# Conditioning sums as rows through DRAM, and a compressed branch with block positions stationary, in a two-layer decoder trunk

## What was changed

The first shift and scale are now made on TensorE: the condition stands in column 0 of a 32-column stationary block, four products write the four quarters of a 2048-wide row to partitions 0, 32, 64 and 96 of one bank, and small products turn that row into columns. For the other conditioning weights, VectorE still accumulates pieces; 48 of the 80 are now handled ahead of attention, the other 32 in it. Their sums over partitions are likewise taken as rows (`reduce_rows`), stored to DRAM (`ada_rows`), and read back as columns (shifts and scales) or broadcast over partitions (gates). The hidden layer of the compressed branch has the positions stationary and the weights moving, its position term is a product of its own (`posr`), and the sum of both is turned back. The 48 gate columns are appended to the values product of `kwvw`. Loads are reordered: x comes first, the output projection's weights are loaded during attention, and experts 1 to 3 after the stores of the tokens. Weights that are multiplied by columns from DRAM have the row order (p k).

```diff
...
+        plan("row", "D", [7])
+        plan("ada0", "D")
+        plan("hT0", "ADA", [4, 5, 6])
+        plan("hT0b", "DADAD")
+        plan("kcvc", "AAAA")
+        plan("ksvs", "AAAAAA")
+        plan("row0", "D", [4])
+        plan("kwvw", "AAAAAA")
+        plan("posr", "A")
+        plan("hid", "A")
+        plan("row1", "D", [5])
+        plan("hidT", "A")
+        plan("cmp", "AA")
+        plan("row2", "D", [6])
...
-                plan("ada0", "D")
-                plan("hT0", "ADADADAD")
-                plan("kcvc", "ADAD")
-                plan("ksvs", "ADADAD")
-                plan("kwvw", "ADADAD")
-                plan("gl", "A")
-                plan("hid", "AAAA")
-                plan("glT", "A")
-                plan("cmp", "DD")
-                plan("rest", "DAAAA")
...
-                if i == NT - 1 and layer == 0:
-                    plan("next", "DAAAA")
+                if layer == 0 and i == NT - 1:
+                    plan("row3", "D", [5])
+                    plan("row4", "D", [6])
...
         def late_buffer(j):
-            return ring[:, 1, (j % DEEP) * PIECE:(j % DEEP + 1) * PIECE]
+            if j < EARLY:
+                s, o = ((2, 4608), (0, 4096), (0, 5120), (1, 4096), (1, 5120))[j % DEEP]
+                return ring[:, s, o:o + PIECE]
+            b = (j - EARLY) % DEEP_LATER
+            return ring[:, 1, PART + b * PIECE:PART + (b + 1) * PIECE]
...
+            def pieces(first, last):
+                for j in range(first, last):
+                    if j >= EARLY + DEEP_LATER:
+                        sp.wait_ge(late_done, j - DEEP_LATER + 1)
+                    elif j >= EARLY:
+                        sp.wait_ge(product, stage["hid"][0] + 1)
+                        sp.wait_ge(late_done, EARLY)
+                    elif j >= DEEP:
+                        sp.wait_ge(late_done, j - DEEP + 1)
+                    of, k, o = late(j)
+                    done, _ = late_arrival(j)
+                    sp.dma_start(late_buffer(j), t["ada_w"][of, k * P:(k + 1) * P, o:o + PIECE]).then_inc(done, 16)
...
+            sp.dma_start(relb[0:BUCKETS, :], t["rel_bias"]).then_inc(rel_ready, 16)
+            sp.dma_start(OH, t["buckets"]).then_inc(oh_in, 16)
+            sp.dma_start(X[:, :, :], t["x"].rearrange("o (i p) n -> p (o i) n", p=P)).then_inc(x_in, 16)
+            ada_item(0, None)
+            sp.wait_ge(prep, 1)
+            bias_rows((0, 0), BB[:, 0, :])
+            bias_rows(CHUNKS[0], rows_of(0))
+            bias_rows(CHUNKS[1], rows_of(1))
+            ada_item(1, None)
+            ada_item(2, None)
+            projection("kcvc", None)
+            pieces(0, 1)
+            projection("ksvs", [(ada_used, 1)])
+            pieces(1, 3)
+            sp.wait_ge(ada_used, 2)
+            pieces(3, 5)
+            projection("kwvw", used(["row"]))
+            pieces(5, 12)
+            matrix("w1k", t["cmp_k_w1"][0], None)
+            pieces(12, 24)
+            sp.wait_ge(product, stage["ada0"][-1] + 1)
+            bias_rows(CHUNKS[2], rows_of(2))
+            matrix("w1v", t["cmp_v_w1"][0], used(["ksvs"]))
+            pieces(24, 42)
...
+                    pieces(42, EARLY)
...
+                        if u == 24:
+                            matrix("wo0.0", t["nsa_w_out"][0][:, 0:512], used(["hid"]) + [(late_done, EARLY)])
+                            load("wo0.1a", ring[:, 0, 4096:6144].rearrange("p (k n) -> p k n", k=4),
+                                 t["nsa_w_out"][0][0:512, 512:1024].rearrange("(k p) n -> p k n", p=P))
+                            load("wo0.1b", ring[:, 2, 4096:6144].rearrange("p (k n) -> p k n", k=4),
+                                 t["nsa_w_out"][0][512:1024, 512:1024].rearrange("(k p) n -> p k n", p=P))
...
+            def gate_rows(layer):
+                c = 3 * layer
+                for sub, (c, o) in enumerate(((c, 0), (c + 1, D))):
+                    sp.dma_start(G[:, layer, sub, :], ada_rows[c:c + 1, o:o + D].to_broadcast([P, D])).then_inc(gates_in, 16)
...
+            for n in (2, 3):
+                first_expert(0, n)
+            wait_evacuated(sp, "row4")
+            for c in (3, 4):
+                sp.dma_start(ada_rows[c:c + 1, :].rearrange("o (j n) -> (o j) n", j=4), rows_of(c)[0:P:32, :]).then_inc(rows_later, 16)
+            sp.wait_ge(rows_out, 48)
+            sp.wait_ge(rows_later, 32)
+            for r, c, o in ((0, 2, 0), (1, 2, D), (2, 3, D), (3, 4, 0)):
+                sp.dma_start(adaC[:, 1, r, :], ada_rows[c, o:o + D].rearrange("(p k) -> p k", p=P)).then_inc(cols_in[1], 16)
+            gate_rows(1)
             norm_params(1)
             expert_loads(0)
             general(0)
             answers_back(0)
-            matrix("wkv", t["shared_w_kv"], None)
+            load("wkv", slot("wkv")[:, 0:KD * 512].rearrange("p (k n) -> p k n", k=KD),
...
+            def store_rows(c):
+                wait_evacuated(pool, f"row{c}")
+                pool.dma_start(ada_rows[c:c + 1, :].rearrange("o (j n) -> (o j) n", j=4), rows_of(c)[0:P:32, :])\
+                    .then_inc(rows_out, 16)
+            def column(r, c, o):
+                pool.wait_ge(rows_out, 16 * (c + 1))
+                pool.dma_start(adaC[:, 0, r, :], ada_rows[c, o:o + D].rearrange("(p k) -> p k", p=P)).then_inc(cols_in[0], 16)
...
+            def ada_rows_of(j, lhs, rhs, start, stop):
+                for n in range(4):
+                    last = mm(bank(j)[32 * n:32 * n + 32, :], lhs, rhs[:, n * 512:(n + 1) * 512], start, stop)
+                return last
...
+            def reduce_rows(c):
+                j, = stage[f"row{c}"]
                 wait_bank(pe, j)
...
-                    mm(bank(j)[:, :], ones[:, :], sums_of[:, o:o + 512], True, True).then_inc(product, 1)
...
+            def first_ada(q):
+                j, = stage["row"]
+                wait_item(pe, f"ada{q}")
+                w = slot(f"ada{q}")[:, 0:CHUNK[q] * PART].rearrange("p (k n) -> p k n", k=CHUNK[q])
+                for kk in range(CHUNK[q]):
+                    k = sum(CHUNK[:q]) + kk
+                    last = ada_rows_of(j, cond32[:, k, :], w[:, kk, :], k == 0, k == KD - 1)
+                return last
...
+            first_ada(2).then_inc(product, 1)
+            j, = stage["ada0"]
+            wait_bank(pe, j)
+            wait_evacuated(pe, "row")
+            for c in range(4):
+                last = mm(bank(j)[:, 4 * c:4 * c + 4], BB[:, 0, c * P:(c + 1) * P], ident[:, 0:P:32], True, True)
+            last.then_inc(product, 1)
...
+            by_columns(stage["kcvc"], as_matrix("kcvc"), (0, P, 2 * P, 3 * P), HT, [*stage["hT0"], *stage["hT0b"]])
             for name in ("ksvs", "kwvw"):
                 wait_item(pe, name)
-                by_columns(stage[name][0:2], as_matrix(name), (0, P), HT)
-                by_tokens(stage[name][2:], as_matrix(name), KVW, KVW, HT)
-            pe.wait_ge(gl_in, 16)
-            j, = stage["gl"]
+                by_columns(stage[name][0:2], as_matrix(name, 512 if name == "ksvs" else WIDE), (0, P), HT)
+                by_tokens(stage[name][2:], as_matrix(name), KVW, KVW, HT) if name == "ksvs" else \
+                    by_tokens(stage[name][2:], as_matrix(name, WIDE), KVW, KVW + 3 * NH, HT)
+                if name == "ksvs":
+                    reduce_rows(0)
...
+            pe.wait_ge(pos_zero, 1)
+            for b, name in enumerate(("w1k", "w1v")):
+                wait_item(pe, name)
...
             last.then_inc(product, 1)
             wait_evacuated(pe, "kcvc")
-            pe.wait_ge(pos_ready, 2)
-            js = iter(stage["hid"])
-            for name, src in (("w1k", KC2), ("w1v", VC2)):
-                wait_item(pe, name)
-                for m in range(2):
-                    j = next(js)
-                    wait_bank(pe, j)
-                    for k in range(CK):
-                        last = mm(bank(j)[:, 0:(NG + 1) * NC], as_matrix(name, 256, CK)[:, k, m * P:(m + 1) * P],
...
+            for b, (name, src) in enumerate((("w1k", KC2), ("w1v", VC2))):
+                w1 = as_matrix(name, 256, CK)
+                blocks_of = src.rearrange("p g u -> p (g u)")
+                for k in range(CK):
+                    last = mm(bank(j)[:, b * 256:(b + 1) * 256], blocks_of[:, k:k + 8 * (P - 1) + 1:8], w1[:, k, :],
+                              k == 0, k == CK - 1)
             last.then_inc(product, 1)
+            reduce_rows(1)
+            j, = stage["hidT"]
+            wait_bank(pe, j)
+            wait_evacuated(pe, "posr")
             wait_evacuated(pe, "hid")
+            for n in range(4):
+                cols = slice(n * P, (n + 1) * P)
+                mm(bank(j)[:, cols], pos_rows[:, cols], add_rows, True, False)
+                last = mm(bank(j)[:, cols], hidden_rows[:, cols], ident[:, :], False, True)
+            last.then_inc(product, 1)
+            wait_evacuated(pe, "hidT")
             j, jv = stage["cmp"]
...
+            reduce_rows(2)
...
```

(82 more changed lines are left out.)

359 lines of the change are left out of this document (179 added, 180 removed).

## What the kernel has to compute

```python
cond = jax.nn.silu(c)
for layer in range(DEPTH):                       # 2
    ada = cond @ ada_w[layer] + ada_b[layer]     # 1024 x 6144 weights
    sh_a, sc_a, g_a, sh_f, sc_f, g_f = jnp.split(ada, 6, axis=-1)
    h = modulate(x, sh_a, sc_a)                  # x * (1 + scale) + shift
    ...                                          # nsa_mixer, or swa_sink_mixer
    x = layer_norm(ALPHA * x + (1.0 + g_a)[:, None, :] * mix, ln_g[layer, 0], ln_b[layer, 0])
    h = modulate(x, sh_f, sc_f)
    ffn = grouped_moe(h, router_w, router_b, moe_w_gate[layer], moe_w_up[layer], moe_w_down[layer])
    x = layer_norm(ALPHA * x + (1.0 + g_f)[:, None, :] * ffn, ln_g[layer, 1], ln_b[layer, 1])

def nsa_mixer(h, w_in, ...):
    q, kc, vc, ksl, vsl, kw, vw, gl = jnp.split(h @ w_in, NSA_SPLITS, axis=-1)
    gates = jax.nn.sigmoid(gl)                   # 48 columns
    k_cmp = compress_blocks(kc, k_pos, k_w1, k_w2)
    v_cmp = compress_blocks(vc, v_pos, v_w1, v_w2)
    ...

def compress_blocks(k, pos, w1, w2):             # 4 groups, 31 blocks of 32 x 64
    chunks = k.reshape(B, G, S // CMP_STRIDE, CMP_STRIDE, dk)
    blocks = jnp.concatenate([chunks[:, :, :-1], chunks[:, :, 1:]], axis=3) + pos
    blocks = blocks.reshape(B, G, S // CMP_STRIDE - 1, CMP_LEN * dk)
    return jax.nn.gelu(blocks @ w1) @ w2         # w1: 2048 x 256, w2: 256 x 64
```

## The kernel as it stood

| what | before |
|---|---|
| time, median of 3 runs | 1212.88 us (1212.68 to 1215.54) |
| the profiled execution's own time | 1214.63 us |
| its span | 1212.9 us |
| TensorE matmul busy | 1001.0 us (83%) |
| TensorE weight load busy | 528.7 us (44%) |
| VectorE busy | 542.0 us (45%) |
| ScalarE busy | 269.3 us (22%) |
| GpSimd busy | 284.6 us (23%) |
| DMA | 232.63 MB, mean 192 GB/s |
| mean granted TensorE clock | 0.899 of full speed |

### Profiler output for the unedited kernel

The page is one execution under the profiler, slowest core; times in us unless marked ns, Lnnn a source line. Parts: engine busy times, 40 slices in busy tenths (PEclk is TensorE's granted clock), DMA queues, the critical chain, the costliest instruction groups (busy, mean ns, idle before and its releaser), DMA issues.

```text
span 1212.9 us, 16235 instructions
## 1 busy us (share of the span) xinstructions
PE 1001.0 (83%) x6265; PEld 528.7 (44%) x6265; DVE 542.0 (45%) x1325; ACT 269.3 (22%) x764; POOL 284.6 (23%) x303
## 2 busy tenths in 40 slices
PE   4799997989897889992999981799999954999940
PEld 3646663555554464481333321454554442333310
DVE  4311203787878942527132326404453555222227
ACT  1111002444444520020121210114451011121200
POOL 4000111352535730101112113005461111112113
PEclk9999998989898979975999995799999966999975
DMA  8942106565665643037599938001046071899832
GB/s 327 388 143 70 36 3 241 158 224 191 220 194 179 223 158 121 0 150 289 215 358 400 411 115 301 1 32 56 18 157 243 0 312 49 312 386 410 339 122 119
DMA packets 66279, 232.63 MB, mean 192 GB/s; under 512 B 7082, under 2 KB 21506, under 8 KB 52850
## 3 DMA queue, kind: packets, MB, share of 16 engines
q1 hardware_dynamic: 57270, 207.69, 46.6%
q0 software_dynamic: 8928, 23.84, 5.3%
HBM read 220.95 MB, written 25.23 MB: 203 GB/s over the span
## 4 chain that ended last, share of the span: by engine, by line
PE 75%; DVE 12%; issue 5%; DMA 3%; POOL 3%; ACT 2%; SPq 0%; DVEq 0%; POOLq 0%; ACTq 0%
PE ps L791 67%; PE ps L949 4%; PE ps L1074 2%; DVE ring L1529 2%; DVE WORK L1566 2%; DVE O L1716 1%; DMA HT<-answers 1%; DMA ring<-in_ada_w 1%; POOL mv L714 1%; DVE XT L1434 1%; PE ps L1016 1%; ACT WORK L1315 1%; PE ps L1110 1%; DVE stats L1806 1%; DMA answers<-WORK,slot_rows 1%
## 5 line engine op out<-in xcount | busy, mean ns | idle before, releaser
L791 PE MATMUL ps<-ring,HT 128*32 128x512 f32 (+1 forms) x1856 | 288.0, 584 | 7.4 <-ACT HT L1356 4.7
L791 PE MATMUL ps<-HT,ring 128*128 128x512 f32 x384 | 180.2, 611 | 9.5 <-ACT G L1303 5.3
L701 POOL TENSOR_SCALAR WORK<-WORK,small,GT 128x128 f32<-128x128 f32 (+3 forms) x128 | 116.2, 917 | 157.3 <-DVE small L1574 156.9
L791 PEld LDWEIGHTS ps<-ring,HT 128*32 128x32 f32 (+1 forms) x1856 | 93.1, 116 | 137.3 <-issue 130.2
L1315 ACT ACTIVATE WORK<-WORK,mins 128x128 f32<-128x128 f32 (+5 forms) x192 | 101.2, 528 | 159.0 <-DVE mins L1566 159.0
L791 PEld LDWEIGHTS ps<-HT,ring 128*128 128x128 f32 x384 | 69.2, 191 | 95.3 <-issue 92.9
L1529 DVE SCALAR_TENSOR_TENSOR ring<-ring,cond 128x1024 f32<-128x1024 f32 x80 | 105.9, 1339 | 0.0
L949 PE MATMUL ps<-ident,WORK 128*128 128x128 f32 x432 | 69.9, 292 | 32.3 <-ACT G L1327 29.1
L791 PE MATMUL ps<-KTV,HT 128*32 128x512 f32 x576 | 87.6, 606 | 1.9 <-ACT HT L1356 1.9
L949 PEld LDWEIGHTS ps<-ident,WORK 128*128 128x128 f32 x432 | 52.8, 149 | 80.2 <-issue 60.0
L791 PE MATMUL ps<-ring,O 128*128 128x512 f32 x192 | 83.7, 593 | 0.7 <-ACT O L1338 0.7
(11 more groups left out here) (213 smaller groups left out, 1128.3 us busy)
## 6 DMA issues: line engine op xcount, KB each, us to landing
ring<-in_ada_w SPq DMA_DIRECT2D x80, 512.0 KB, 4.2
ring<-in_moe_w_gate SPq DMA_DIRECT2D x24, 1024.0 KB, 8.7
ring<-in_moe_w_up SPq DMA_DIRECT2D x24, 1024.0 KB, 11.3
ring<-in_moe_w_down SPq DMA_DIRECT2D x24, 1024.0 KB, 9.5
KTV<-in_moe_w_gate SPq DMA_DIRECT2D x8, 1024.0 KB, 11.0
KTV<-in_moe_w_up SPq DMA_DIRECT2D x8, 1024.0 KB, 13.6
KTV<-in_moe_w_down SPq DMA_DIRECT2D x8, 1024.0 KB, 11.8
ring<-in_ada_w SPq DMA_DIRECT2D x2, 3072.0 KB, 12.8
```

Of the source, the lines that this page charges most:

```text
L701: ins = nc.gpsimd.tensor_scalar(p, p, inverse[:, u % 4, a:a + 1], GT[:, i, g:g + 1], ALU.mult, ALU.mult)
L791: return nc.tensor.matmul(out, lhsT, rhs, start=start, stop=stop)
```

## A guess before measuring

The prediction saw the front phase bound by data arrival, VectorE sums, then almost unbroken TensorE, and attention's longer units by TensorE. Its terms: 1213 - 32 (front) - 15 (attention) - 23 (after attention) = 1143 us, range 1122 to 1166 us.

## Measured

New time over old: 0.9479, so faster.

The changed kernel takes 1149.85 us (median of 4 runs, 1146.46 to 1151.56) against 1212.78 us in the same comparison: ratio 0.9479, interval 0.9454 to 0.9504, 62.9 us less. The forecast was 1143 us, 1122 to 1166. The profiled execution has a span of 1147.1 us against 1212.9 us, 65.8 us less. Three first instructions of TensorE cut both traces into stages, and so show where that went.

The account below looks back on a forecast made before the run.

Parts of the forecast that it names:

- The first sums on TensorE, and the projections' start at 38 us: Front phase: first sums as 64 32-column products, about 10 us mostly while weights arrive; projections start near 38 us, 14 us earlier.
- The hidden layer: Compressed branch before attention: 32 products of 256 columns replace 64, about 15 us; with position term and gates, 18 us less.
- VectorE's relief in attention: Attention: 48 of 80 late pieces move ahead, 64 us of VectorE work; part of TensorE's idle time returns, 15 us.
- Behind attention: After attention: two groups of row products replace one-column and ones-products; last normalization exposed for some 3 us; 23 us less.
- The feared other side: Early pieces starve hidden weights, DRAM round trips hold up attention and modulation, expert weights arrive late: 1225 us; slower given 0.04.

## Afterwards

### Why the forecast of 1143 us held, and where a step of it missed

The change made the kernel 62.9 us faster by the medians, 1212.78 to 1149.85 us, because it took work out of three places where TensorE or VectorE was the limit: 21.6 us ahead of attention (17.0 of them by the compressed branch's hidden layer), 22.1 us in it, and 24.1 us between it and the experts. These are from the two traces, whose spans differ by 65.8 us, 1212.9 and 1147.1 us; behind them the new kernel has 1.9 us more, which lies within the spread of other traces of the same code. The forecast, 70 us in all, named these three places, and put the first at 32, the second at 15 and the third at 23 us. That the total came within 7 us is in part luck: 10.4 us too much in the first place and 7.1 us too little in the second largely cancel.

**The first sums on TensorE, and the projections' start at 38 us: this step missed.** The step said that TensorE forms the sums while the weights arrive, so that the projections start 14 us before their old 52.0 us. They started at 47.4 us. TensorE waited 5.1 us for the first conditioning weights, which lie behind x in the new order of loads, then worked without a gap from 22.0 to 42.9 us through those products and the compressed-bias products between them, at a granted clock of 0.67 from 30 to 40 us. The forecast had counted about 10 us of conditioning products and hidden most of them; it had not put the bias products (7.7 us in that gapless stretch) in the same queue, and it had no fall of the clock in it, although the old kernel ran that stretch at 1.00. The conditioning products took 13.1 us; with all bias products ahead of them, at a clock of 1.00, the same 64 records took 9.7 us. With x loaded behind the weights the projections start 5.0 us earlier and the whole stage ends 5.0 us earlier, so this much is load order. With all bias products ahead of the conditioning products the start moves by 2.7 us and the clock stays at 1.00, but 1.3 us of that is lost again, since VectorE then waits for early pieces, whose loads are issued later. Five traces with the same front start the projections at 46.6 to 51.4 us, the later the lower the clock was between 40 and 50 us (0.88 to 0.59), so a good part of the 2.7 us can be clock. Both together were not tried, so how the rest of the 9 us is shared stays open.

The Trainium skill, "TensorE: Matmul & The Clock Gate", section "What's actually happening", says that the engine's default state is the throttled one and that activity releases it. The traces here do not bear that out at the start: the clock shows as 1.00 in the first 20 us, where TensorE is busy for 3.3 and 5.4 us of each ten, and falls where it works without a gap. 0.67 of 2.4 GHz over 10 us is a mean, with part of the stretch at each of the two levels, 1.2 and 2.4 GHz. Ahead of the fall TensorE had waited 5.1 us and then run conditioning products and 5.2 us of 16-column bias products. A long wait is not what it takes: with x behind the weights the waits were 1.3 and 0.4 us, and the clock fell to 0.66 all the same, while with the bias products first the waits were 2.9 and 2.6 us and it stayed at 1.00. All six traces in which the two kinds alternate show the fall; why they do was not tested.

**The hidden layer: right, for a reason that the forecast had not seen.** It said that 32 products of 256 columns take about 15 us where 64 took 36.3, and that with position term, turning back and shorter gates 18 us are saved. The two new groups took 15.9 us, and the stretch from the gates' product (now the position term) to the first query product went from 47.2 to 26.5 us. Less 2.6 us for the 48 wider columns and 1.1 us for a row reduction ahead of it, that is 17.0 us. With the weights stationary again the same layer took 30.3 us. In that run, a record moving 128 columns with a stride of 8 elements took 237 ns, and one moving 124 adjacent columns on loads of the same weights 114 ns. So the old layer was slow because its moving operand was strided: 1.85 ns a column against 0.92. 155 columns at 1.85 ns make 287 ns; a record of the old kernel took 284. In the new layer the strided operand is the stationary one; its loads take 336 ns instead of 209, largely beside the products, which cost 249 ns for 256 columns. The Trainium skill, "SBUF — State Buffer", section "Door 1: The DMA port swizzle (why `[64,N]` ≈ `[32,N]`)", states lines of 16 bytes, that is 4 float32, and a penalty for each access that crosses to a new one. A stride of 8 float32 crosses every time, and the doubling agrees with that; no run here tried other strides.

**VectorE's relief in attention: right in kind, 15 us forecast and 22.1 us measured.** The step said that 48 multiplications of 128x1024 move ahead of attention and that part of TensorE's idle time comes back. This is the main cause of the shorter attention: with 48 multiplications put back, spread as in the old kernel and moving no data, attention took 263.9 us against 242.5 us, and the old kernel 264.6 us. The freed memory traffic is not needed to explain it. TensorE's waits for bank copies over this stage went from 26.4 to 12.4 us, and with the work put back to 25.1 us. Waits are not all of it: of the 22.1 us, 13.3 were idle time of TensorE, and 8.8 busy time on the same work, at a mean granted clock of 0.95 instead of 0.90; with the work put back the clock was 0.92. The forecast named the idle time and the clock of 0.83 in a stretch, but took the longer units as bound by TensorE and so kept the term too small. How the work is placed counts as much: the same 48 multiplications in bursts of two and three lengthened attention by 36.5 us.

**Behind attention: right, 23 us forecast and 24.1 us measured.** It counted 27.5 us of column and ones products away, 2 us of row products in, and 3 us of an exposed normalization. From the first product behind attention to the turning of the third tile TensorE went from 86.8 to 58.8 us, 28.0 us less: the old products held it for 13.9 and 16.2 us from their start to that of the next group, the new ones for 1.9 us. The 27.5 us of the forecast were short of that because its row for the ones products, 8.5 us, held 10 of their 16 records; all 16 were busy for 11.7 us. The route from there to the end of the router then grew from 14.4 to 17.1 us, as the normalization is no longer hidden. Another 1.2 us is lost up to the experts. The tokens' gathers landed in 6.9 us instead of 4.2 us; the broadcasts of gates and norm parameters were issued just ahead of them, 495 to 497 us. That they cause it was not tested. With the 48 column products put back, unused, the stage grew by 13.6 us, so more than half of this stage's gain is those products alone. They cost clock too: around them it was 0.66 to 0.68, and around the row products that took their place 1.00.

**The feared other side did not come.** The forecast named 1225 us for early pieces that starve the hidden weights, round trips through DRAM that hold up attention, and late expert weights. In the changed kernel TensorE shows no wait from 47.4 us to the end of the hidden layer, though 48 pieces of 512 KB pass beside it. The limit is near, all the same: with all bias products first, where the loads behind the first conditioning weights are issued 5.6 us later, VectorE waited 13.1 us for its last six pieces and TensorE 1.1 us for it. With x behind the weights, where the projections start 5.0 us earlier, TensorE did not wait for them.

### What to carry to other kernels

Work that is off the chain in one stage may be on it in another: move it to a stage where its engine has idle time, and spread what stays in small portions, as bursts cost more than the same work one by one (36.5 against 21.4 us here). When a load order or an engine's own queue is rearranged, add up all that stands in that queue, and not only the work that the change names. Let a strided float32 operand be the stationary one, or lay it out so that the moving columns are adjacent; only a stride of 8 elements was measured here.

### What the runs showed of the hardware that was not expected

- A float32 product moving 128 columns with a stride of 8 elements takes 237 ns a record, one moving 124 adjacent columns 114 ns.
- Loading a stationary 128x128 float32 operand with that stride takes 336 ns, against 190 to 209 ns for an adjacent one.
- The granted clock between 30 and 40 us was 0.66 to 0.78 in five traces where conditioning and bias products alternate, and 1.00 where all bias products came first; with an earlier start of the alternation, the fall came earlier (0.66 between 20 and 30 us).
- The same products in attention kept TensorE busy for 227.1 us at a mean granted clock of 0.90, beside 37.5 us of idle time, and for 218.3 us at 0.95, beside 24.2 us.
- One-column products with full weight loads, without a gap, run at a granted clock of 0.66 to 0.68, where the wide products around them have 1.00, and what stands behind them pays for it as well: two row reductions took 3.5 us instead of 1.9.
